# Gates of equal experts summed by adding transfers in memory, in place of a merge on VectorE

## The chip, the cores and the metric

The kernel runs on one core of a Trainium2 chip. Its engines work side by side: TensorE (PE, matmuls; PEld is its weight load), VectorE (DVE), ScalarE (ACT), GpSimd (POOL) and SyncE (SP, which issues transfers). POOL also issues transfers, among them the indirect ones, whose addresses come from a list in on-chip memory. The metric is the device time of one execution in microseconds (us); lower is better.

## The reference, cut to what matters

One layer of a hybrid encoder (state space and stick-breaking heads), then a PEER mixer over 16,384 experts of one neuron each, for 1024 prompt tokens and 32 sample tokens. The change lies in the mixer:

```python
best, flat = lax.top_k(cand, PEER_TOPK)          # 8 heads x 16 experts of each token
expert = row * N_KEYS + col
gate = jax.nn.softmax(best, axis=-1)
act = gelu(einsum('lhkd,ld->lhk', take(u_tab, expert), xr))
out = einsum('lhk,lhkd->ld', gate * act, take(v_tab, expert))
```

Within a head a token's 16 experts differ; two heads of a token may choose the same expert, and then their gates add up.

## The kernel before, in words

For six of the nine token tiles (the dense ones, 768 tokens) the kernel computes the activation of every expert and multiplies it with a matrix of gates that is zero nearly everywhere: `scratch_gates`, 128 key blocks x 128 experts x 768 tokens, in device memory. The other three tiles (sparse) gather 8 KB rows of their chosen experts instead. Four stages matter, each closed by a barrier of all engines:

- `routing_phase`, here **routing**: TensorE runs 80 steps of dense activations (48 matmuls each, names `route_`). Beside it VectorE finds the 128 experts and gates of one tile after another (`tile`). ScalarE has an exponential in each tile, put behind a step of its own by the table `EXP_AT`: VectorE's last part of tile i waits for it. Tiles 0 to 5 are then merged (`merge`): for each of 128 slots one VectorE instruction compares the tile's experts with the slot's and sums the gates that are equal, so that each slot of `routes.merged` holds the full sum for its expert. POOL writes gates to memory (`Scatter.issue`, L1585): one indirect transfer for a slot, 128 single elements of 4 bytes, one per token.
- `hidden_phase`, **hidden**: 46 more steps of TensorE (`hid_`), for which ScalarE and VectorE split the weights; POOL issues gathers of sparse rows (L1632) and between them more scatters; VectorE uses each gathered row twice (L1643, L1666).
- `value_phase`, **pass 1** and **pass 2** of 128 steps (`val_`): pass 1 covers tiles 0 to 2, pass 2 tiles 3 to 5. SP loads values, gates and activations of each step. Ahead of a pass it waits until every scatter of its three tiles has landed; the loads of the pass stand behind that wait.

What sets the order on POOL: 768 scatters, in groups of 16 (one tile, one head), tiles 0 to 2 first. `ROUTE_SCATTERS` says how many belong to routing, `HIDDEN_SCATTERS` = 500 how many are out by the end of hidden; the other 268 are spread over the first 122 steps of pass 1. In routing nothing but two waits holds POOL back: the tile has to be ready, and a group waits for the landing of the tile's group before it. `SCATTER_FROM` only spreads counts over steps, and POOL waits for no step in routing. Gathers and scatters stand in one queue on POOL, in the order of the code.

Of the kernel before, what the change touches and what calls it, by code (L numbers as in the profile page):

```python
# [20 lines left out]
ALU = mybir.AluOpType  # L21
AX = mybir.AxisListType

P = 128
# [34 lines left out]
DENSE_TILES = 6  # L59
# [7 lines left out]
HK = PEER_HEADS * TOPK  # L67
# [6 lines left out]
VB = 4  # L74
ZERO_COLS = 1024
ZERO_DMAS = KEYS * P * DENSE // (P * ZERO_COLS)
SAME_ROWS = 8
EXP_AT = (3, 7, 18, 29, 40, 51, 62, 73, 77)
SCATTER_FROM, ROUTE_SCATTERS = 17, 350
HIDDEN_SCATTERS = 500  # L80
HIDDEN_UNITS, FIRST_PASS_UNITS = 104, 80
FIRST_SPLITS = 40
# [1464 lines left out]
class Routes:  # L1547


    def __init__(self, nc, ctx, consts):  # L1550
        def sb(name, shape, dt=F32):
            return ctx.enter_context(nc.sbuf_tensor(f"routes_{name}", shape, dt))

        self.nc = nc
        self.gate = sb("gate", [P, TILES, HK])
        self.at = sb("at", [P, TILES, HK], U32)
        self.token_ids = sb("token_ids", [P, DENSE_TILES])
        self.merged = sb("merged", [P, DENSE_TILES, HK])
        self.packed_gate, self.packed_at = sb("packed_gate", [P, SAMPLE]), sb("packed_at", [P, SAMPLE], U32)
        self.routed = ctx.enter_context(nc.semaphore("routed"))  # L1560
        self.merged_ready = ctx.enter_context(nc.semaphore("merged_ready"))
        self.packed = ctx.enter_context(nc.semaphore("routes_packed"))
        self.scattered = [ctx.enter_context(nc.semaphore(f"scattered{i}")) for i in range(DENSE_TILES)]


class Scatter:
# [11 lines left out]
    def issue(self, pool, count):  # L1578
        for i, h, k in self.units[self.done:self.done + count]:
            slot = h * TOPK + k  # L1580
            if k == 0:
                pool.wait_ge(self.routes.merged_ready, HK * (i + 1))
                if h:
                    pool.wait_ge(self.routes.scattered[i], 16 * TOPK * h)
            pool.indirect_dma_start(self.t["gates"].rearrange("c r (l o) -> (c r l) o", o=1),  # L1585
                                    bass.IndirectOffsetOnAxis(ap=self.routes.at[:, i, slot:slot + 1], axis=0),
                                    self.routes.merged[:, i, slot:slot + 1], None).then_inc(self.routes.scattered[i], 16)
        self.done += count


# [82 lines left out]
    return [total * (i + 1) // steps - total * i // steps for i in range(steps)]  # L1673


def routing_phase(nc, consts, t, x_hi, x_lo, top_v, top_i, routes, scatter, mixed, zeroed):

    with phase(nc, "route") as (sb, ps, sem, blk):  # L1680
# [4 lines left out]
        best_v, best_i = sb("best_v", [P, PEER_HEADS, TOPK]), sb("best_i", [P, PEER_HEADS, TOPK], U32)  # L1685
        half_i, half = sb("half_i", [P, 2, PEER_HEADS, TOPK], U32), sb("half", [P, 2, HK])
        rows, expert = sb("rows", [P, 2, HK]), sb("expert", [P, DENSE_TILES, HK])
        same = mixed[:, 1, :SAME_ROWS * HK].rearrange("p (s k) -> p s k", s=SAME_ROWS)
        shifted = sb("shifted", [P, PEER_HEADS, TOPK])
        total = sb("total", [P, PEER_HEADS])  # L1690
        early = ReadyHidden(nc, t, sb, ps, sem, x_hi, x_lo, EARLY_RETRIEVE, EARLY_ROUTE)
# [5 lines left out]
        with blk as block:  # L1697
# [41 lines left out]
            def _(dve):  # L1739
# [57 lines left out]
                                            ALU.mult).then_inc(routes.routed, 1)  # L1797
                    held(dve, routes.routed, i + 1, passed)

                def merge(i):  # L1800

                    for slot in range(HK):
                        row = same[:, slot % SAME_ROWS]
                        if i or slot >= SAME_ROWS:
                            dve.wait_ge(routes.merged_ready, HK * i + slot - SAME_ROWS + 1)
                        nc.vector.scalar_tensor_tensor(row, expert[:, i], expert[:, i, slot:slot + 1], routes.gate[:, i],  # L1806
                                                       ALU.is_equal, ALU.mult,
                                                       accum_out=routes.merged[:, i, slot:slot + 1]).then_inc(routes.merged_ready, 1)

                dve.wait_ge(ids_landed, 16)  # L1810
                for i, at in enumerate(ROUTE_ORDER):
                    tile(i, at)
                    if 1 <= i <= DENSE_TILES:
                        merge(i - 1)


def hidden_phase(nc, t, x_hi, x_lo, sparse, scatter, uses):
# [281 lines left out]
def build(nc, t):  # L2099

    with ExitStack() as ctx:
# [9 lines left out]
        mixed = sb("mixed", [P, DC, TOK])  # L2111
# [36 lines left out]
        with ExitStack() as late:  # L2148

            n_hi = late.enter_context(nc.sbuf_tensor("n_hi", [P, DC, TOK], F32R))  # L2150
            n_lo = late.enter_context(nc.sbuf_tensor("n_lo", [P, DC, TOK], F32R))
            with nc.sbuf_tensor("w2_row", [P, D], F32) as w2_row:
                mix_phase(nc, consts, mixed, n_hi, n_lo, w2_row, t)
            with ExitStack() as tops:
                top_v = tops.enter_context(nc.sbuf_tensor("top_v", [P, TILES, HALVES, TOPK], F32))
                top_i = tops.enter_context(nc.sbuf_tensor("top_i", [P, TILES, HALVES, TOPK], F32))
                retrieval_phase(nc, t, n_hi, n_lo, t["w_q"], t["keys"], top_v, top_i, mixed[:, 0, :ZERO_COLS], zeroed)
                routing_phase(nc, consts, t, n_hi, n_lo, top_v, top_i, routes, scatter, mixed, zeroed)
            sparse = Sparse(nc, late, t, routes, mixed)
            uses = spread_evenly(HIDDEN_UNITS, LATE - 2) + [0, 0]  # L2160
            hidden_phase(nc, t, n_hi, n_lo, sparse, scatter, uses)
            value_phase(nc, t, sparse, scatter, routes, mixed, n_hi, n_lo)
# [98 lines left out]
```

## Time and profile before

| | us |
|---|---|
| median of 3 runs | 3716.87 (3714.58 to 3726.5) |
| span of the profiled execution | 3720.5 |
| busy: TensorE / VectorE / ScalarE / POOL | 3348.8 / 2517.4 / 1100.5 / 1810.8 |
| 768 scatters of POOL (L1585), busy | 935.0 |

The shares of busy time are means over stages with different limits, so the profile is read stage by stage, with windows and with the order of time on one engine. An entry in square brackets behind a row is the idle time of the engine just ahead of it, and what ended it. A POOL transfer's duration is POOL's own time for it, not the time until the data has landed. PEclk is the clock granted to TensorE as a share of the full one.

### The profile page before, as it was taken

The numbers are of one execution on the slowest core, as the hardware profiler recorded it, in microseconds if no ns is written. First come the engines' busy times: TensorE is split into PE (matmuls) and PEld (weight loads), VectorE is DVE, ScalarE is ACT, GpSimd is POOL, SyncE is SP. The second block draws the span as 40 slices with busy tenths as digits, with TensorE's granted clock in tenths as the row PEclk, the third lists the DMA queues.
The fourth block names the chain that finished last, engine by engine and source line by source line (L and its number), as shares of the span: only waits on it lengthen the run. The fifth ranks groups of instructions, "written<-read, shape, count | busy, mean of one in ns | idle before, by whom it ended". The sixth has DMA issues, their size and how long they took to land. (4 is left out here: it accounts for less than half of the span.)

```text
span 3720.5 us, 48818 instructions
## 1 busy us (share of the span) xinstructions
PE 3348.8 (90%) x16719; PEld 2852.6 (77%) x16719; DVE 2517.4 (68%) x6029; ACT 1100.5 (30%) x2170; POOL 1810.8 (49%) x1506
## 2 busy tenths in 40 slices
PE   4998778899989989999998999959999987989888
PEld 4998644444779989999998888857887765767776
DVE  4921765344338988777774677639887778989895
ACT  2322233334322211111112222214433334333333
POOL 4881077400041003777771688867888872333320
PEclk9999878798889999999999999989999998999999
DMA  4794079500349235555556899979999989999995
GB/s 174 295 350 189 15 241 315 205 1 1 119 184 406 78 125 172 172 172 172 172 172 204 318 359 341 351 273 372 365 351 355 350 312 355 398 392 400 390 371 177
DMA packets 291089, 945.44 MB, mean 254 GB/s; under 512 B 55456, under 2 KB 156960, under 8 KB 232000
## 3 DMA queue, kind: packets, MB, share of 16 engines
q1 hardware_dynamic: 186240, 457.68, 34.9%
q0 software_dynamic: 102912, 478.63, 34.5%
q10 hardware_dynamic: 1728, 6.49, 0.4%
q8 instruction: 113, 1.85, 0.2%
q14 instruction: 96, 0.79, 0.1%
HBM read 742.76 MB, written 199.45 MB: 253 GB/s over the span
## 5 line engine op out<-in xcount | busy, mean ns | idle before, releaser
L1585 POOL DMA_INDIRECT scratch_gates<-routes_merged,routes_at x768 | 935.0, 1217 | 591.8 <-DVE mixed L1806 321.8
L2034 PE MATMUL val_acc<-n_hi 128*128 128x512 f32 x1536 | 615.9, 401 | 136.5 <-DVE n_lo L2069 132.7
L2036 PE MATMUL val_acc<-n_hi,n_lo 128*128 128x512 f32 x1536 | 608.4, 396 | 0.0
L2035 PE MATMUL val_acc<-n_lo,n_hi 128*128 128x512 f32 x1536 | 608.4, 396 | 0.0
L1632 POOL DMA_INDIRECT sparse_rows<-in_uv_rows,routes_at x256 | 378.5, 1479 | 459.7 <-DVE mixed L1666 342.7
L1643 DVE CUSTOM_DVE_ANT_0 sparse_rows<-sparse_rows,mixed 128x1024 f32<-128x1024 f32 x288 | 351.6, 1223 | 199.6 <-DMA sparse_rows<-in_uv_rows,routes_at 165.3
L2034 PEld LDWEIGHTS val_acc<-n_hi 128*128 128x128 f32 x1536 | 294.5, 192 | 228.8 <-DVE n_lo L2058 149.0
L122 PE MATMUL route_hidden<-n_hi,route_u_both 128*128 128x384 f32 x1280 | 432.6, 338 | 11.4 <-DMA route_u_both<-scratch_u_split 11.4
L123 PE MATMUL route_hidden<-n_lo,route_u_both 128*128 128x384 f32 x1280 | 434.2, 339 | 0.0
L124 PE MATMUL route_hidden<-n_hi,route_u_both 128*128 128x384 f32 x1280 | 432.9, 338 | 0.0
L1666 DVE SCALAR_TENSOR_TENSOR mixed<-sparse_rows,sparse_coef,mixed 128x1024 f32<-128x1024 f32 x288 | 364.6, 1283 | 9.8 <-ACT sparse_coef L1657 9.6
L2036 PEld LDWEIGHTS val_acc<-n_hi,n_lo 128*128 128x128 f32 x1536 | 294.4, 192 | 63.6
L2035 PEld LDWEIGHTS val_acc<-n_lo,n_hi 128*128 128x128 f32 x1536 | 294.9, 192 | 60.0
L2058 DVE TENSOR_TENSOR n_lo<-val_v_raw,n_hi 128x1024 fp32r<-128x1024 f32 x256 | 313.0, 1223 | 31.8 <-ACT n_hi L2006 31.8
L2006 ACT ACTIVATE n_hi<-val_v_raw 128x1024 fp32r<-128x1024 f32 x256 | 268.7, 1050 | 206.6 <-PE val_acc L2036 143.5
L122 PE MATMUL hid_hidden<-n_hi,hid_u_hi 128*128 128x384 f32 x736 | 259.4, 352 | 54.7 <-DVE hid_u_lo L1475 54.5
L123 PE MATMUL hid_hidden<-n_lo,hid_u_hi 128*128 128x384 f32 x736 | 254.9, 346 | 0.0
L124 PE MATMUL hid_hidden<-n_hi,hid_u_lo 128*128 128x384 f32 x736 | 254.0, 345 | 0.0
L122 PEld LDWEIGHTS route_hidden<-n_hi,route_u_both 128*128 128x128 f32 x1280 | 241.2, 188 | 11.7 <-DMA route_u_both<-scratch_u_split 11.7
L1471 ACT ACTIVATE route_hidden_out<-route_hidden 128x384 f32<-128x384 f32 x160 | 78.7, 492 | 565.0 <-PE route_hidden L124 564.9
L124 PEld LDWEIGHTS route_hidden<-n_hi,route_u_both 128*128 128x128 f32 x1280 | 241.4, 189 | 0.0
L123 PEld LDWEIGHTS route_hidden<-n_lo,route_u_both 128*128 128x128 f32 x1280 | 241.2, 188 | 0.0
(293 smaller groups left out, 6305.7 us busy)
## 6 DMA issues: line engine op xcount, KB each, us to landing
val_v_raw<-in_v_rows SPq DMA_DIRECT2D x256, 512.0 KB, 7.2
route_u_both<-scratch_u_split SPq DMA_DIRECT2D x80, 1024.0 KB
scratch_gates<-mixed POOLq DMA_DIRECT2D x96, 512.0 KB, 51.6
val_gate<-scratch_gates SPq DMA_DIRECT2D x256, 192.0 KB, 7.9
val_coef<-scratch_hidden SPq DMA_DIRECT2D x256, 192.0 KB
scratch_u_split<-inproj_u_both POOLq DMA_DIRECT2D x40, 1024.0 KB, 5.1
scratch_u_split<-sb_u_both POOLq DMA_DIRECT2D x40, 1024.0 KB, 5.2
scratch_hidden<-route_hidden_out SPq DMA_DIRECT2D x160, 192.0 KB
```

The source lines that it names most:

```text
L122: nc.tensor.matmul(out, w_hi[:, k, :], x_hi[:, k, tok], start=(k == 0), stop=False)
L123: nc.tensor.matmul(out, w_hi[:, k, :], x_lo[:, k, tok], start=False, stop=False)
L124: last = nc.tensor.matmul(out, w_lo[:, k, :], x_hi[:, k, tok], start=False, stop=(k == DC - 1))
L1585: pool.indirect_dma_start(self.t["gates"].rearrange("c r (l o) -> (c r l) o", o=1), bass.IndirectOffsetOnAxis(ap=self.routes.at[:, i, slot ...
L1632: pool.indirect_dma_start(self.rows[:, n % BUFS], None, self.t["uv_rows"], bass.IndirectOffsetOnAxis(ap=self.index(u, s), axis=0)).then_in ...
L1643: self.nc.vector.tensor_tensor_reduce(row, row, self.x[u], 1.0, 0.0, ALU.mult, ALU.add, self.hidden[:, u, s:s + 1]).then_inc(self.dotted, 1)
L1666: self.nc.vector.scalar_tensor_tensor(self.y[u], self.rows[:, n % BUFS, D:], self.coef[:, u, s:s + 1], self.y[u], ALU.mult, ALU.add).then_ ...
L2006: nc.scalar.activation(v_hi[:, s], v_raw[:, s], ACT.Copy).then_inc(v_split, 1)
L2034: nc.tensor.matmul(out, c_hi[:, s, tok], v_hi[:, s, to], start=(j == 0), stop=False)
L2035: nc.tensor.matmul(out, c_hi[:, s, tok], v_lo[:, s, to], start=False, stop=False)
L2036: last = nc.tensor.matmul(out, c_lo[:, s, tok], v_hi[:, s, to], start=False, stop=(j == KEYS - 1))
L2058: nc.vector.tensor_tensor(v_lo[:, s], v_raw[:, s], v_hi[:, s].bitcast(F32), ALU.subtract).then_inc(v_ready, 1)
```

## The change

`merge`, its buffer `routes.merged` and the semaphore `merged_ready` go. POOL waits for `routed` (the tile's gates, unmerged) and writes each gate with an adding transfer: `compute_op=ALU.add`, the element in memory plus the gate. The groups' order and their waits for landing stay. `EXP_AT` puts the nine exponentials behind steps 3, 8, 13 and so on to 43, where it had 3, 7, 18 and so on to 77. Routing gets 430 scatters in place of 350; hidden keeps the sum of 500, so its part falls from 150 to 70; pass 1 keeps 268. `SCATTER_FROM` goes from 17 to 6.

```diff
-SAME_ROWS = 8
-EXP_AT = (3, 7, 18, 29, 40, 51, 62, 73, 77)
-SCATTER_FROM, ROUTE_SCATTERS = 17, 350
+EXP_AT = (3, 8, 13, 18, 23, 28, 33, 38, 43)
+SCATTER_FROM, ROUTE_SCATTERS = 6, 430
...
             if k == 0:
-                pool.wait_ge(self.routes.merged_ready, HK * (i + 1))
+                pool.wait_ge(self.routes.routed, i + 1)
                 if h:
                     pool.wait_ge(self.routes.scattered[i], 16 * TOPK * h)
             pool.indirect_dma_start(self.t["gates"].rearrange("c r (l o) -> (c r l) o", o=1),
                                     bass.IndirectOffsetOnAxis(ap=self.routes.at[:, i, slot:slot + 1], axis=0),
-                                    self.routes.merged[:, i, slot:slot + 1], None).then_inc(self.routes.scattered[i], 16)
+                                    self.routes.gate[:, i, slot:slot + 1], None,
+                                    compute_op=ALU.add).then_inc(self.routes.scattered[i], 16)
...
-                def merge(i):
-
-                    for slot in range(HK):
-                        row = same[:, slot % SAME_ROWS]
-                        if i or slot >= SAME_ROWS:
-                            dve.wait_ge(routes.merged_ready, HK * i + slot - SAME_ROWS + 1)
-                        nc.vector.scalar_tensor_tensor(row, expert[:, i], expert[:, i, slot:slot + 1], routes.gate[:, i],
-                                                       ALU.is_equal, ALU.mult,
-                                                       accum_out=routes.merged[:, i, slot:slot + 1]).then_inc(routes.merged_ready, 1)
-
                 dve.wait_ge(ids_landed, 16)
                 for i, at in enumerate(ROUTE_ORDER):
                     tile(i, at)
-                    if 1 <= i <= DENSE_TILES:
-                        merge(i - 1)
```

On VectorE in routing, from the end of tile 1 into tile 2, before:

```order
L1791 RECIPROCAL route_total<-route_total 128x8
L1793 SCALAR_TENSOR_TENSOR routes_at<-route_expert,routes_token_ids 128x128
L1796 TENSOR_TENSOR routes_gate<-route_shifted,route_total 128x128
L1806 SCALAR_TENSOR_TENSOR mixed,routes_merged<-route_expert,routes_gate 128x128 x128
L1753 TENSOR_TENSOR route_wide_buf<-top_v 128x2048
L1757 MAX route_best_v<-route_wide_buf 128x8 x8
```

and now:

```order
L1788 RECIPROCAL route_total<-route_total 128x8
L1790 SCALAR_TENSOR_TENSOR routes_at<-route_expert,routes_token_ids 128x128
L1793 TENSOR_TENSOR routes_gate<-route_shifted,route_total 128x128
L1750 TENSOR_TENSOR route_wide_buf<-top_v 128x2048
L1754 MAX route_best_v<-route_wide_buf 128x8 x8
```

The 128 merges of tile 0 that stood between the two tiles are gone, and so are those of tiles 1 to 5 behind the tiles that follow them.

On POOL from routing into hidden, before:

```order
L1585 DMA scratch_gates<-routes_merged,routes_at 12582912x1 x350
L1697 UNCONDITIONAL_BRANCH
L108 ISA
L1844 UNCONDITIONAL_BRANCH
L1632 DMA sparse_rows<-in_uv_rows,routes_at 128x2048 x8
L1585 DMA scratch_gates<-routes_merged,routes_at 12582912x1 x3
L1632 DMA sparse_rows<-in_uv_rows,routes_packed_at 128x2048
L1632 DMA sparse_rows<-in_uv_rows,routes_at 128x2048
L1585 DMA scratch_gates<-routes_merged,routes_at 12582912x1 x3
```

and now:

```order
L1582 DMA scratch_gates<-routes_gate,routes_at 12582912x1 x430
L1694 UNCONDITIONAL_BRANCH
L107 ISA
L1829 UNCONDITIONAL_BRANCH
L1630 DMA sparse_rows<-in_uv_rows,routes_at 128x2048 x8
L1582 DMA scratch_gates<-routes_gate,routes_at 12582912x1
L1630 DMA sparse_rows<-in_uv_rows,routes_packed_at 128x2048
L1630 DMA sparse_rows<-in_uv_rows,routes_at 128x2048
L1582 DMA scratch_gates<-routes_gate,routes_at 12582912x1 x2
```

80 scatters moved ahead of the barrier, and between the gathers of hidden one or two stand where three or four stood.

## Rows read from the trace of the kernel before

**Rows 1.** Page, part 4: the chain that ended last, by line.

```profile
POOL scratch_gates L1585 9%; DMA val_coef<-scratch_hidden 5%; POOL sparse_rows L1632 3%; DVE n_lo L2058 2%; DVE mixed L1666 2%; DVE sparse_rows L1643 1%; PE val_acc L2034 1%; PE val_acc L2036 1%; PE val_acc L2035 1%; DVE val_coef L2064 1%; DVE n_lo L2069 1%; DMA out_y<-val_y 0%; SPq L1985 0%; SPq L1982 0%; DVE val_y L1956 0%
```

**Rows 2.** Windows: routing, hidden, pass 1; PE, PEld, DVE, ACT, POOL.

```profile
1335.00:2013.00 678.00, 677.18 (x3840) 676.86 (x3840) 502.22 (x2242) 104.64 (x187) 383.85 (x350) 1.00 0.55 169
2020.00:2498.00 478.00, 409.80 (x2208) 403.48 (x2208) 304.39 (x360) 124.15 (x347) 362.03 (x260) 0.93 0.90 331
2500.00:3071.00 571.00, 530.33 (x2286) 434.89 (x2286) 452.83 (x618) 220.44 (x414) 444.18 (x345) 0.96 0.96 350
```

**Rows 3.** POOL in order of time, at the ends of its three scatter stretches.

```profile
1446.47 2.26 POOL L1585 DMA_INDIRECT scratch_gates<-routes_merged,routes_at  x1 [316.03 <-DVE mixed L1806]
...
1953.40 0.96 POOL L1585 DMA_INDIRECT scratch_gates<-routes_merged,routes_at  x1 [0.30 <-issue]
2020.34 0.99 POOL L1632 DMA_INDIRECT sparse_rows<-in_uv_rows,routes_at  x1 [65.97 <-DMA routes_packed_at<-routes_at]
...
2489.20 0.97 POOL L1585 DMA_INDIRECT scratch_gates<-routes_merged,routes_at  x1 [0.30 <-issue]
...
3069.05 0.97 POOL L1585 DMA_INDIRECT scratch_gates<-routes_merged,routes_at  x1 [0.30 <-issue]
```

**Rows 4.** SP's transfers in order of time, where pass 2 begins.

```profile
3039.16 0.44 SPq L1988 DMA_DIRECT2D val_coef<-scratch_hidden  x1
3071.37 0.33 SPq L1982 DMA_DIRECT2D val_v_raw<-in_v_rows  x1
```

**Rows 5.** TensorE in order of time: the first matmul of pass 2.

```profile
3083.14 0.76 PE L2034 MATMUL val_acc<-n_hi 128*128 128x512 f32 x1 [21.11 <-DVE n_lo L2069]
```

**Rows 6.** POOL scatters, groups by line: routing, hidden, pass 1 in turn.

```profile
L1585 POOL DMA_INDIRECT scratch_gates<-routes_merged,routes_at x350 | 383.9, 1097 | 440.1 <-DVE mixed L1806 321.8 <-issue 109.5 <-DMA scratch_gates<-routes_merged,routes_at 8.8
...
L1585 POOL DMA_INDIRECT scratch_gates<-routes_merged,routes_at x150 | 207.9, 1386 | 59.6 <-issue 45.1 <-DMA scratch_gates<-routes_merged,routes_at 14.5
...
L1585 POOL DMA_INDIRECT scratch_gates<-routes_merged,routes_at x268 | 343.2, 1281 | 92.1 <-issue 81.6 <-POOLq L108 10.5
```

**Rows 7.** POOL in order of time: a scatter in routing beside a merge.

```profile
1606.92 1.06 POOL L1585 DMA_INDIRECT scratch_gates<-routes_merged,routes_at  x1 [0.30 <-issue]
```

**Rows 8.** VectorE groups by line, of routing: the merge.

```profile
L1806 DVE SCALAR_TENSOR_TENSOR mixed<-route_expert,routes_gate 128x128 f32<-128x128 f32 x768 | 210.5, 369 | 1.3 <-DVE routes_gate L1796 1.1
...
L1806 DVE DVE_READ_ACCUMULATOR mixed<-route_expert,routes_gate 128x1 f32 x768 | 80.4, 105 | 0.0
```

**Rows 9.** VectorE in order of time: tiles 0 and 1 of routing.

```profile
1375.36 0.29 DVE L1796 TENSOR_TENSOR routes_gate<-route_shifted,route_total 128x128 f32<-128x128 f32 x1
...
1390.50 0.29 DVE L1767 TENSOR_TENSOR route_shifted<-route_best_v 128x128 f32<-128x128 f32 x1
...
1410.10 0.28 DVE L1796 TENSOR_TENSOR routes_gate<-route_shifted,route_total 128x128 f32<-128x128 f32 x1
```

**Rows 10.** ScalarE in order of time: first and last step of routing.

```profile
1346.68 0.49 ACT L1471 ACTIVATE route_hidden_out<-route_hidden 128x384 f32<-128x384 f32 x1 [3.72 <-PE route_hidden L124]
...
2012.44 0.49 ACT L1471 ACTIVATE route_hidden_out<-route_hidden 128x384 f32<-128x384 f32 x1 [3.72 <-PE route_hidden L124]
```

**Rows 11.** POOL groups by line, of the whole span: direct transfers.

```profile
L1531 POOL DMA_DIRECT2D scratch_u_split<-inproj_u_both x40 | 22.8, 569 | 11.9 <-POOL inproj_u_both L1544 11.9
...
L1527 POOL DMA_DIRECT2D mixed<-in_peer_u x40 | 21.6, 541 | 0.5 <-issue 0.5
```

**Rows 12.** TensorE in order of time: the last matmul of hidden.

```profile
2476.53 0.34 PE L124 MATMUL hid_hidden<-n_hi,hid_u_lo 128*128 128x384 f32 x1
```

**Rows 13.** Waits in hidden: who, for whom, total, times, longest.

```profile
DVE sparse_rows L1643 <- DMA sparse_rows<-in_uv_rows,routes_at: 107.3, 45, 7.6
...
PE hid_hidden L122 <- DVE hid_u_lo L1475: 54.5, 15, 13.3
```

**Rows 14.** Windows of 100 us: pass 1 with scatters, pass 2 without.

```profile
2600.00:2700.00 100.00, 100.00 (x442) 82.78 (x442) 89.17 (x122) 42.21 (x82) 81.31 (x62) 1.00 1.00 367
3300.00:3400.00 100.00, 93.94 (x391) 74.50 (x390) 92.54 (x127) 39.74 (x85) 34.57 (x21) 0.97 1.02 400
```

More of the change, by code:

```diff
@@ L1557, in __init__ @@
         self.token_ids = sb("token_ids", [P, DENSE_TILES])
-        self.merged = sb("merged", [P, DENSE_TILES, HK])
         self.packed_gate, self.packed_at = sb("packed_gate", [P, SAMPLE]), sb("packed_at", [P, SAMPLE], U32)
         self.routed = ctx.enter_context(nc.semaphore("routed"))
-        self.merged_ready = ctx.enter_context(nc.semaphore("merged_ready"))
         self.packed = ctx.enter_context(nc.semaphore("routes_packed"))
@@ L1673, in spread_evenly, with routing_phase @@
     return [total * (i + 1) // steps - total * i // steps for i in range(steps)]
-def routing_phase(nc, consts, t, x_hi, x_lo, top_v, top_i, routes, scatter, mixed, zeroed):
+def routing_phase(nc, consts, t, x_hi, x_lo, top_v, top_i, routes, scatter, zeroed):
     with phase(nc, "route") as (sb, ps, sem, blk):
@@ L1687, in routing_phase @@
         rows, expert = sb("rows", [P, 2, HK]), sb("expert", [P, DENSE_TILES, HK])
-        same = mixed[:, 1, :SAME_ROWS * HK].rearrange("p (s k) -> p s k", s=SAME_ROWS)
         shifted = sb("shifted", [P, PEER_HEADS, TOPK])
@@ L2157, in build @@
                 retrieval_phase(nc, t, n_hi, n_lo, t["w_q"], t["keys"], top_v, top_i, mixed[:, 0, :ZERO_COLS], zeroed)
-                routing_phase(nc, consts, t, n_hi, n_lo, top_v, top_i, routes, scatter, mixed, zeroed)
+                routing_phase(nc, consts, t, n_hi, n_lo, top_v, top_i, routes, scatter, zeroed)
             sparse = Sparse(nc, late, t, routes, mixed)
```

## The prediction

> **What bounds the kernel now.** I began with the page's chain, since it says which work ended last: its largest single line is POOL's scatter, with POOL's gathers not far behind [rows 1]. Then the windows by stage, each read for the engine that has no time to spare. In routing TensorE is busy for 677.18 of 678 us at full clock, and POOL for 383.85 [rows 2]. In hidden and pass 1 TensorE falls short (409.80 of 478, 530.33 of 571) at a granted clock of 0.93 and 0.96. POOL looks free there, too (362.03 and 444.18 busy), but its order of time shows 0.30 us of issue ahead of every transfer [rows 3], which is not counted as busy: 150 scatters at 1.386 [rows 6] and 110 gathers fill hidden, and in pass 1 some 346 transfers at about 1.28 to 1.31 plus 0.30 make 550 of 571 us. POOL is full in both.
>
> The handover from pass 1 to pass 2 shows what that costs. POOL's last scatter starts at 3069.05 [rows 3]. SP, which waits for its landing, issued nothing from 3039.16 to 3071.37 [rows 4], and TensorE then stands for 21.11 us until 3083.14 [rows 5]. So whatever POOL's time for a scatter becomes, pass 1 pays for it 268 times. Hidden ends the same way, smaller: TensorE's last matmul is at 2476.53 [rows 12], POOL's last scatter at 2489.20 [rows 3]. Routing is the other way round: POOL is through at 1954.4, TensorE's last step at 2012.9 [rows 3, 10].
>
> **The merge that goes.** 768 compare instructions of 0.369 us and as many reads of 0.105 free 291 us of VectorE in routing [rows 8]. VectorE isn't the bound there, so this is worth nothing by itself. It has two side effects. A tile's gates are ready when the tile is: 1375.65 for tile 0 [rows 9], where POOL started at 1446.47 [rows 3], so POOL starts 71 us earlier. And a scatter beside a merge takes 1.06 us against 0.96 alone [rows 7, 3].
>
> **The moved exponentials.** A step of routing is (2012.44 - 1346.68)/79 = 8.43 us [rows 10], so one exponential every 5 steps gives a tile 42 us. VectorE's tile takes 1410.10 - 1375.36 = 35 us and has the maxima that ScalarE waits for after 15 us [rows 9]. ScalarE therefore doesn't wait and TensorE isn't held: nothing. If that cover were gone, TensorE's 80 steps would pay, since ScalarE empties its accumulators.
>
> **The 80 scatters that move.** In routing 350 scatters took 1446.47 to 1954.4, 1.45 us each with their waits. Without merges beside about half of them I take 1.40: 430 x 1.40 = 602, from 1376 to 1978, which leaves 35 us under TensorE's end. At today's price the move is hidden. In hidden POOL loses 80 of 260 transfers, 80 x (1.386 + 0.30) = 135 us, and the gathers come out sooner. What is late next is TensorE: 46 steps of 8.43 are 388 us, and it needs some 7 us to start, against 457 from 2020 to 2477 [rows 3, 12]. So at most 62 us come back, and about 10 more of POOL's tail. Of TensorE's wait 54.5 us are for VectorE's weight split, which stands behind VectorE's 107.3 us of waiting for gathers [rows 13]. The transfer engines are already at 0.90 there [rows 2], so some of that waiting stays. I take **-45**, between -15 and -72.
>
> **The add, which the trace doesn't show.** Call e what it adds to POOL's time for one scatter. The lower end is 0: the list and the elements are the same. Below 0 is excluded, since an adding write does all that a plain one does, and VectorE's absence is counted above. The upper end is a second indexed pass of 128 elements: 0.97 us, what a scatter or a gather takes when nothing disturbs POOL [rows 3]. Between the two, the memory's element must be read before it can be written, which gives POOL 128 more addresses to lay out. A direct transfer of 128 rows costs POOL 0.54 in all, and twice the bytes 0.57 [rows 11]; part of 0.54 is the cost of any transfer. I take half of it, **e = 0.27**, as that row is the nearest to 128 more addresses without a second list. The sum:
>
> - Routing: 430 x 0.27 = 116 on POOL, less the 35 us of slack: +81. The barrier makes all engines wait for it.
> - Hidden: -45; POOL's 180 transfers at 1.69 and 70 x 0.27 make 323 us, below TensorE's 388.
> - Pass 1: POOL is the bound, 268 x 0.27 = +72.
> - Waits for landing between groups: three in routing cost 8.8 us [rows 6]. There are about six places where a tile's groups follow each other; a landing a microsecond longer makes 6 us. Counted at nothing.
>
> 81 - 45 + 72 = +108. The profiled execution has a span of 3720.5 and the median is 3716.87; I add the difference to the median: **3825**.
>
> The Trainium skill (DMA: Bandwidth & Descriptors, Rules for kernel authors) says that an accumulating transfer reads its destination and writes it later, with nothing to hold the bytes between, and that the earlier one's semaphore has to be awaited. No run here shows it yet; the kept waits between groups are what it asks for, and by it the added read is real, as in the sum above, where a write that only carried a mark would give 3672.
>
> **The rivals.**
>
> *Faster, e below about 0.08.* POOL may lay out the second address beside the first, at no time of its own. For it: an indexed gather (0.99) and an indexed scatter (0.96) cost the same [rows 3], though the list is on the reading side in one and on the writing side in the other, and doubled bytes add only 0.03 to a direct transfer [rows 11]. Against it: an index costs 0.97 - 0.54 = 0.43 us, so addresses aren't free. Then routing is hidden, pass 1 as before and hidden gives its 45: 3717 - 45 = 3672 (3645 to 3700). The point where it tips: 698 e - 35 = 45, e = 0.115 us, an eighth of a scatter. The Trainium skill (GPSIMD Engine Reference, When to use GPSIMD) has a pair of POOL's cores do this work, one for reads, one for writes; by that rule the second set of reads might fit under the longer half, e near 0 and 3672, and the equal price of gather and scatter agrees with it.
>
> *Slower by far, e near 0.97.* The adding scatter costs two indexed passes. Routing 430 x 0.97 - 35 = 382, pass 1 260, hidden -40: 3717 + 602 = 4319. For it: the destination's addresses come from the list too, and the price of a list is in the rows. Against it: it would need the two passes one after the other.
>
> *No change: the transfer engines pay.* In pass 1 with scatters the engines are full (1.00) at 367 GB/s; in pass 2 without, they are full (1.02) at 400 [rows 14]. 62 POOL transfers in that window, some 48 of them scatters (62 x 268/346), cost 8% of 100 us: 0.17 us of all engines each. If the add doubles that and POOL pays nothing, pass 1 gets 268 x 0.17 = +46 against hidden's -45: 3718. With e = 0.27 this lies beside POOL's 72 and adds little.
>
> *The change doesn't do what it says*: a group that waits for landings could hold POOL so long that 430 aren't out by routing's end; this acts as a larger e and is in the range.
>
> **How the numbers follow.** The forecast (e between 0.15 and 0.6: 3742 to 4060) gets 0.42, the far slower case 0.13, the faster one 0.34. The transfer engines and an e around the tipping point get 0.11, nearly all of it within 0.3% (11 us), which is about what a measurement of this kernel can tell from no change. So faster 0.34, same 0.10, slower 0.56. The forecast's own range is 3742 to 4060. Both signs hold much, so the range goes from 3650, where hidden gives 67 and e is nothing, to 4200, where e is 0.8 (routing 309, pass 1 214, hidden -40): below and above it I leave about a tenth each.
>
> **What would show it.** The scatter's mean in routing: 1.0 to 1.05 means the faster rival, 1.3 the forecast, 1.9 the far slower one. The first scatter should start near 1376. TensorE's last step of routing should stay near 2013; the first gather of hidden, today 2020.34 [rows 3], should come near 2100 by the forecast and near 2020 by the faster rival. The stretch of hidden should shrink from 478 to about 435. Pass 1 should grow from 571 to about 640, with SP's gap and TensorE's stall ahead of pass 2 longer than 32 and 21 us. If POOL's scatters are as short as before and pass 1 is longer, the transfer engines have paid. The forecast is wrong if routing ends where it ended: then e is under 0.1. It is also wrong if hidden doesn't shrink though POOL has fewer transfers there: then the gathers' landing bound it, not their issue.

## The result, and the profile after

The changed kernel takes 4001.27 us (median; 3998.1 to 4002.24), the kernel before 3717.86 us (3714.58 to 3726.5) beside it: a ratio of 1.0753, 95% interval 1.0731 to 1.0775. It is slower by 283 us, where 108 were forecast. The profiled execution has a span of 4000.4 us, 279.9 more than that of before.

The page of the changed kernel, first its busy times, then TensorE and POOL in 40 slices of 100 us with TensorE's granted clock and the transfer engines' share, the POOL queue's packets, and the scatters' group (the code has moved up: the scatter is line 1582 now, the gather 1630):

```profile
PE 3376.0 (84%) x16719; PEld 2865.6 (72%) x16719; DVE 2312.6 (58%) x4493; ACT 1098.2 (27%) x2170; POOL 2199.2 (55%) x1506
...
PE   5998699899899899999910699979888785978898
...
POOL 4870187000130178888878678768888885323320
PEclk9999687789899999999965799989899887999999
DMA  4793188102393377777722799999999987999995
...
q0 software_dynamic: 188928, 478.63, 37.6%
...
L1582 POOL DMA_INDIRECT scratch_gates<-routes_gate,routes_at x768 | 1322.4, 1722 | 505.5 <-DVE routes_gate L1793 245.9
```

Two things stand out. TensorE has a hole from some 2020 to 2240 us (the digits 1 and 0), in which its granted clock falls to 0.5, its lower level of 1.2 GHz; and the mean scatter takes 1722 ns. The groups of before had means of 1097, 1386 and 1281 ns [rows 6].

Windows by stage (length; busy time of PE, PEld, DVE, ACT, POOL; granted clock; transfer engines' share; GB/s): TensorE's part of routing, the stretch in which only POOL works, hidden, pass 1, pass 2:

```profile
1335.00:2013.00 678.00, 671.20 (x3807) 671.20 (x3808) 295.39 (x710) 103.64 (x185) 521.67 (x321) 0.99 0.71 171
2020.00:2228.00 208.00, 0.00 (x0) 0.00 (x0) 0.00 (x0) 0.00 (x0) 165.14 (x107) 0.51 0.23 1
2228.00:2637.00 409.00, 389.71 (x2208) 389.39 (x2208) 305.43 (x360) 123.50 (x347) 302.89 (x180) 0.98 1.01 387
2637.00:3350.00 713.00, 568.20 (x2286) 457.36 (x2286) 452.64 (x618) 218.62 (x414) 586.52 (x346) 0.89 0.92 280
3350.00:4000.00 650.00, 564.35 (x2326) 441.38 (x2326) 540.32 (x743) 252.23 (x500) 164.86 (x101) 0.95 0.93 355
```

Against [rows 2], hidden has shrunk from 478 to 409 us, pass 1 has grown from 571 to 713, and between routing and hidden stands a stretch of 208 us in which TensorE, VectorE and ScalarE do nothing. (In pass 1 TensorE is also busy for longer, 568.20 us against 530.33 for the same 2286 matmuls, at a granted clock of 0.89 against 0.96. That lies in the shadow of POOL, whose busy time there grew from 444.18 to 586.52 us, by as much as the passes in the table below.) POOL in order of time at its first scatter and at the end of that stretch, and the first matmul of hidden:

```profile
1383.11 3.11 POOL L1582 DMA_INDIRECT scratch_gates<-routes_gate,routes_at  x1 [245.85 <-DVE routes_gate L1793]
...
2221.38 1.55 POOL L1582 DMA_INDIRECT scratch_gates<-routes_gate,routes_at  x1 [0.30 <-issue]
2223.24 1.55 POOL L1582 DMA_INDIRECT scratch_gates<-routes_gate,routes_at  x1 [0.30 <-issue]
2232.92 1.01 POOL L1630 DMA_INDIRECT sparse_rows<-in_uv_rows,routes_at  x1 [8.12 <-POOLq L107]
...
2238.15 0.69 PE L121 MATMUL hid_hidden<-n_hi,hid_u_hi 128*128 128x384 f32 x1 [219.19 <-DVE hid_u_lo L1474]
```

A scatter that nothing disturbs now takes 1.55 us, with 0.30 of issue ahead of it as in [rows 3], where it took 0.96 or 0.97. The first gather of hidden, at 2020.34 in [rows 3], starts at 2232.92, and TensorE has stood for 219.19 us. The row names VectorE's weight split as the releaser, but that split stood behind the barrier, which waited for POOL.

POOL's scatters by line, in windows of those four stages in turn (routing, stall, hidden, pass 1; a few lie at the seams), and at the end its gathers of pass 1 after and before:

```profile
L1582 POOL DMA_INDIRECT scratch_gates<-routes_gate,routes_at x325 | 528.4, 1626 | 356.6 <-DVE routes_gate L1793 245.9 <-issue 101.5 <-DMA scratch_gates<-routes_gate,routes_at 9.3
...
L1582 POOL DMA_INDIRECT scratch_gates<-routes_gate,routes_at x106 | 164.7, 1554 | 39.7 <-issue 33.1 <-DMA scratch_gates<-routes_gate,routes_at 6.5
...
L1582 POOL DMA_INDIRECT scratch_gates<-routes_gate,routes_at x70 | 133.2, 1903 | 21.3 <-issue 21.3
...
L1582 POOL DMA_INDIRECT scratch_gates<-routes_gate,routes_at x268 | 497.6, 1857 | 88.2 <-issue 81.4 <-POOLq L107 6.8
L1630 POOL DMA_INDIRECT sparse_rows<-in_uv_rows,routes_at x70 | 79.9, 1141 | 41.3 <-issue 20.7 <-DVE mixed L1664 20.6
...
L1632 POOL DMA_INDIRECT sparse_rows<-in_uv_rows,routes_at x70 | 91.6, 1309 | 42.4 <-DVE mixed L1666 21.3 <-issue 21.1
```

Only 325 of the 430 are out when TensorE has done its steps. In the stall the mean is the undisturbed 1554 ns, and beside the loads of hidden and pass 1 it is 1.86 to 1.90 us.

The end of pass 1, SP's, POOL's and TensorE's rows:

```profile
3300.52 0.43 SPq L1973 DMA_DIRECT2D val_coef<-scratch_hidden  x1
3349.55 0.33 SPq L1967 DMA_DIRECT2D val_v_raw<-in_v_rows  x1
...
3346.41 1.55 POOL L1582 DMA_INDIRECT scratch_gates<-routes_gate,routes_at  x1 [0.30 <-issue]
...
3360.90 0.76 PE L2019 MATMUL val_acc<-n_hi 128*128 128x512 f32 x1 [34.00 <-DVE n_lo L2054]
```

SP's gap is 49 us in place of 32 [rows 4], TensorE's stall 34.0 in place of 21.11 [rows 5].

To see where the 279.9 us of the spans came from, I cut each span at five instants: the first and the last eviction of TensorE's steps in routing, the first and the last matmul of hidden, and the first gate load of pass 1. The pieces, in us, for the two kernels and nine of those told of below, from the first and last starts of these groups:

| kernel | ahead of routing | TensorE's routing | to hidden | hidden's matmuls | to pass 1 | both passes | span |
|---|---|---|---|---|---|---|---|
| before | 1342.5 | 669.9 | 13.3 | 450.5 | 26.6 | 1217.7 | 3720.5 |
| after | 1349.1 | 669.9 | 219.1 | 389.1 | 13.4 | 1359.8 | 4000.4 |
| plain_writes | 1335.4 | 670.0 | 13.1 | 389.5 | 14.5 | 1217.7 | 3640.2 |
| add_only | 1352.2 | 670.0 | 134.1 | 501.9 | 32.1 | 1357.5 | 4047.8 |
| moved_only | 1353.8 | 815.6 | 13.3 | 389.9 | 13.6 | 1215.4 | 3801.6 |
| scatters_430 | 1344.5 | 670.0 | 72.1 | 389.0 | 13.4 | 1218.0 | 3707.0 |
| scatters_390 | 1335.8 | 669.9 | 17.7 | 391.4 | 20.6 | 1215.0 | 3650.4 |
| add_330 | 1353.0 | 670.0 | 21.9 | 536.9 | 37.2 | 1362.7 | 3981.7 |
| merge_first | 1344.3 | 670.0 | 17.4 | 389.2 | 13.8 | 1216.4 | 3651.1 |
| merge_first_540 | 1340.8 | 669.9 | 17.3 | 388.5 | 18.3 | 1170.0 | 3604.8 |
| merge_first_570 | 1337.6 | 669.9 | 17.4 | 425.9 | 21.8 | 1167.8 | 3640.4 |

After less before: 6.6 ahead of routing, which the change doesn't touch and which differs from one execution to the next, 0 in TensorE's routing, +205.8 in the stall, -61.4 and -13.2 in hidden and behind it, +142.1 in the passes: 279.9.

### The profile page after: what moved, and what is told of

Its sections match the earlier page's. It is cut to its first block and busy times, and to the rows that moved or that the text cites. A ratio compares the mean times of both kernels' runs of the same rounds, so it can differ in the third digit from the quotient of the medians.

```text
span 4000.4 us, 47282 instructions
## 1 busy us (share of the span) xinstructions
PE 3376.0 (84%) x16719; PEld 2865.6 (72%) x16719; DVE 2312.6 (58%) x4493; ACT 1098.2 (27%) x2170; POOL 2199.2 (55%) x1506
## 3 DMA queue, kind: packets, MB, share of 16 engines
q0 software_dynamic: 188928, 478.63, 37.6%
## 5 line engine op out<-in xcount | busy, mean ns | idle before, releaser
L1582 POOL DMA_INDIRECT scratch_gates<-routes_gate,routes_at x768 | 1322.4, 1722 | 505.5 <-DVE routes_gate L1793 245.9
L2019 PE MATMUL val_acc<-n_hi 128*128 128x512 f32 x1536 | 632.5, 412 | 227.1 <-DVE n_lo L2054 223.0
L2020 PE MATMUL val_acc<-n_lo,n_hi 128*128 128x512 f32 x1536 | 620.7, 404 | 0.0
L2021 PE MATMUL val_acc<-n_hi,n_lo 128*128 128x512 f32 x1536 | 618.9, 403 | 0.0
L121 PE MATMUL hid_hidden<-n_hi,hid_u_hi 128*128 128x384 f32 x736 | 250.4, 340 | 219.2 <-DVE hid_u_lo L1474 219.2
L1664 DVE SCALAR_TENSOR_TENSOR mixed<-sparse_rows,sparse_coef,mixed 128x1024 f32<-128x1024 f32 x288 | 363.5, 1279 | 21.9 <-ACT sparse_coef L1655 21.3
L2020 PEld LDWEIGHTS val_acc<-n_lo,n_hi 128*128 128x128 f32 x1536 | 303.4, 198 | 61.7
L121 PEld LDWEIGHTS hid_hidden<-n_hi,hid_u_hi 128*128 128x128 f32 x736 | 138.9, 189 | 219.5 <-DVE hid_u_lo L1474 219.5
```

The source lines that it names most:

```text
L121: nc.tensor.matmul(out, w_hi[:, k, :], x_hi[:, k, tok], start=(k == 0), stop=False)
L1664: self.nc.vector.scalar_tensor_tensor(self.y[u], self.rows[:, n % BUFS, D:], self.coef[:, u, s:s + 1], self.y[u], ALU.mult, ALU.add).then_ ...
L2019: nc.tensor.matmul(out, c_hi[:, s, tok], v_hi[:, s, to], start=(j == 0), stop=False)
L2020: nc.tensor.matmul(out, c_hi[:, s, tok], v_lo[:, s, to], start=False, stop=False)
L2021: last = nc.tensor.matmul(out, c_lo[:, s, tok], v_hi[:, s, to], start=False, stop=(j == KEYS - 1))
```

## The experiments

**Theory A**: an adding scatter holds POOL some 0.58 us longer, and all of the loss follows from that. **Theory B**: the moved scatters and exponentials, or the missing merges, cost the time. **Theory C**: the transfer engines pay, since the add moves more packets (the POOL queue's 188,928 were 102,912, so 112 more for each of 768 scatters). **Theory D**: the add is bearable, and 430 was only too many for routing.

**plain_writes: everything but the add.**

```
-                                    self.routes.gate[:, i, slot:slot + 1], None,
-                                    compute_op=ALU.add).then_inc(self.routes.scattered[i], 16)
+                                    self.routes.gate[:, i, slot:slot + 1], None).then_inc(self.routes.scattered[i], 16)
```

> The changed kernel with one thing undone: a scatter writes its gates plainly, without the add (so where one token reaches an expert through two heads, the last gate stands and not the sum). Numbers, moved exponentials, missing merges stay as changed. Theory A (the add holds POOL 0.58 us longer per scatter, and all 283 us come from that): 430 scatters at 0.97 + 0.30 = 1.27 to 1.35 us from 1383 end at 1930 to 1965, under TensorE's routing; hidden keeps its 70 us gain; pass 1 is back near 571: 3640 to 3670. Theory B (the moved scatters and exponentials or the missing merges cost the time, not the add): near 4001. Theory C (the transfer engines pay for 128 small packets in place of 16): the same as A in time, but POOL's scatter would be as long as with the add.

Measured: 3642.87 us, 0.981 of before (0.9781 to 0.984). POOL's scatters by line, in the window of routing and in that of pass 1, and POOL's handover to hidden:

```profile
L1582 POOL DMA_INDIRECT scratch_gates<-routes_gate,routes_at x430 | 462.2, 1075 | 411.7 <-DVE routes_gate L1792 245.1 <-issue 138.0 <-DMA scratch_gates<-routes_gate,routes_at 28.5
...
L1582 POOL DMA_INDIRECT scratch_gates<-routes_gate,routes_at x267 | 343.7, 1287 | 81.5 <-issue 81.5
...
2013.31 0.99 POOL L1629 DMA_INDIRECT sparse_rows<-in_uv_rows,routes_at  x1 [15.17 <-DMA routes_packed_at<-routes_at]
```

All 430 are out 15 us ahead of hidden's first gather, and the passes take 1217.7 us, to a tenth what they took before. The scatters are short again, so the form of the write sets their length: A holds, and C's sign, scatters as long as with the add, isn't there. B alone can't be: with the same numbers and without merges the kernel is faster than before. The add costs 4001 - 3643 = 358 us in this schedule, and the rest of the change brought 75.

**add_only: nothing but the add, on the kernel before.**

```
-                                    self.routes.merged[:, i, slot:slot + 1], None).then_inc(self.routes.scattered[i], 16)
+                                    self.routes.merged[:, i, slot:slot + 1], None,
+                                    compute_op=ALU.add).then_inc(self.routes.scattered[i], 16)
```

> The kernel before with the add alone: its 768 scatters of merged gates add in place of writing, 350 in routing as before (so an expert that a token reaches through two heads counts its merged gate twice). Theory A: routing 350 x 0.58 = 203 less some 60 of slack behind POOL's last scatter, +140; hidden 150 x 0.58, +87; pass 1 +141, as in the changed kernel: 3718 + 368 = 4086, between 4050 and 4110. Theory B: near 3718. Theory C (the transfer engines pay, 0.45 less 0.17 us of all of them per scatter, and POOL pays only where they are full): routing nothing, hidden and pass 1 418 x 0.28 = +117: 3835.

Measured: 4047.98 us, 1.088 of before (1.084 to 1.092); the profiled span is 327.3 longer. The table has it piece by piece: +120.8 in the stall (140 expected), +51.4 and +5.5 in hidden (87 expected), +139.8 in the passes (141 expected). A's places are right, though the time lies 2 us under its range. Hidden was over-estimated by 30, and POOL's scatters by line, in the window from 2156 to 2692 us, show the place (two of the 152 lie at a seam):

```profile
L1585 POOL DMA_INDIRECT scratch_gates<-routes_merged,routes_at x152 | 271.6, 1787 | 65.6 <-issue 45.4 <-DMA scratch_gates<-routes_merged,routes_at 11.9 <-POOLq L108 8.3
```

A plain scatter takes 1.386 us in hidden [rows 6], an adding one 1.787: the add costs 0.40 there, and 150 x 0.40 is 60, close to the 57 measured. Why it costs less beside hidden's loads than alone stays open. C's 3835 is out: with 350 in routing a stall of 134 us appears, in which the transfer engines move next to nothing (0 GB/s, at a share of 0.23).

**four_forms: prices side by side.** The scatters of a group take one of four forms, by `h % 4`:

```
+            if h % 4 == 0:    # at[:, ...], gate[:, ...], compute_op=ALU.add
+            elif h % 4 == 1:  # at[:, ...], gate[:, ...]
+            elif h % 4 == 2:  # at[:64, ...], gate[:64, ...], compute_op=ALU.add
+            else:             # at[:64, ...], gate[:64, ...]
```

> Prices side by side: the changed kernel, in which the heads 0 and 4 add from 128 partitions, 1 and 5 write plainly from 128, 2 and 6 add from 64, 3 and 7 write plainly from 64 (so half of the tokens get no gates from four heads, and some sums are overwritten). If POOL's price of the add goes with the elements (two addresses for each): plain 0.97 and 0.50 to 0.75 us for 128 and 64, add 1.55 and 0.8 to 1.05, the difference halves to 0.29. If it is a fixed price of the adding form: the difference is 0.58 for both. If POOL is only held by its queue or by the transfer engines: the first adding scatters of a group, with the queue empty, take 0.97.

POOL's instructions of the four lines within routing (min/median/max in ns), in the order above:

```profile
L1585 POOL DMA_INDIRECT scratch_gates<-routes_gate,routes_at x96: 1549/1559/3099, 1372.3 to 1932.1; - x96
...
L1588 POOL DMA_INDIRECT scratch_gates<-routes_gate,routes_at x96: 954/958/2970, 1409.2 to 1960.1; - x96
...
L1591 POOL DMA_INDIRECT scratch_gates<-routes_gate,routes_at x96: 1418/1422/3526, 1434.9 to 1991.4; - x96
...
L1594 POOL DMA_INDIRECT scratch_gates<-routes_gate,routes_at x89: 892/897/3035, 1468.0 to 2008.8; - x89
```

The add costs 1.549 - 0.954 = 0.595 us for 128 elements and 1.418 - 0.892 = 0.526 for 64. Half of the elements save 0.07 of it; a straight line through these two points, which is as much as they allow, leaves 0.46 that doesn't depend on the elements. The price lies close to the fixed one of the expectation, and far from one that goes with the elements (0.29). The plain scatter is of the same kind: 64 elements fewer save 0.06 of 0.95. POOL is not merely held by a full queue now and then, either: of the 96 adding scatters none took less than 1.549 us. The time, 3789.05 us in one run, lies between those of the plain and the adding kernel.

**direct_add: adding without a list.** In retrieval, behind the transfers that clear the gates:

```
+                for c in range(16):
+                    pool.dma_start(t["probe"][c], zeros[:, c:c + 1]).then_inc(probed, 16)
+                pool.wait_ge(probed, 16 * 16)
+                for c in range(16):
+                    pool.dma_start(t["probe"][c], zeros[:, c:c + 1], accum_op=ALU.add).then_inc(probed, 16)
+                pool.wait_ge(probed, 16 * 32)
```

> The price of adding without a list: the changed kernel, with 32 more direct transfers of 128 single elements on POOL in retrieval, where POOL has no other work, to a tensor of their own: 16 that write, then 16 that add. Theory A1 (adding itself costs POOL a fixed 0.5 us, list or no list): 0.5 to 0.6 us for a write, 1.0 to 1.2 for an add. Theory A2 (adding costs only where the addresses come from a list): both 0.5 to 0.6. The kernel's own time stays within 10 us of 4001.

POOL in order of time (start, length, instruction, count), and the adds by line (min/median/max in ns, first and last start):

```profile
1119.36 8.48 POOL L1311 DMA_DIRECT2D scratch_probe<-mixed  x16
1232.90 0.90 POOL L1314 DMA_DIRECT2D scratch_probe<-mixed  x1 [105.07 <-issue]
1234.49 13.15 POOL L1314 DMA_DIRECT2D scratch_probe<-mixed  x15 [0.68 <-issue]
...
L1314 POOL DMA_DIRECT2D scratch_probe<-mixed x16: 852/3039/5584, 1232.9 to 1242.1; - x16
```

A direct write takes 8.48/16 = 0.53 us, the price of [rows 11]. The first add, with POOL's queue empty ahead of it, takes 0.90, and the shortest of the others 0.852. Those 15 overlap: they start 0.54 us apart, as the writes do, but end 0.88 apart, and their records grow to 5.6 us. From 1236 to 1248 us the transfer engines are busy at some 0.8, so the 15 alone don't say whether POOL or the transfers set their pace; that the 16 writes kept to 0.54 beside transfer engines at 1.03 speaks for POOL, without settling it. By the first add, then, adding without a list costs POOL about 0.37 us more: under the 0.5 that A1 expected. A2 doesn't fit it, and some 60% of the scatter's 0.59 is there with no list. This rests on one undisturbed record. The kernel's time, 3992.32 us in one run, is within the 10 us allowed.

**moved_only: the new numbers with the merges kept.**

```
-EXP_AT = (3, 7, 18, 29, 40, 51, 62, 73, 77)
-SCATTER_FROM, ROUTE_SCATTERS = 17, 350
+EXP_AT = (3, 8, 13, 18, 23, 28, 33, 38, 43)
+SCATTER_FROM, ROUTE_SCATTERS = 6, 430
```

> The kernel before with the change's numbers alone: 430 scatters in routing from step 6, exponentials every 5 steps; merges and plain writes stay. Theory A: POOL starts near 1446 as before, since the merges of tile 0 have to be ready; 430 scatters at 1.45 us end near 2070, 55 us behind TensorE, or near 2020 if the moved exponentials let the merges come sooner; hidden gains 45 to 70: 3650 to 3710. Theory B: slower than before by most of the 283 us, 3900 to 4000.

Measured: 3796.23 us, 1.021 of before (1.018 to 1.0239): slower by 78, a miss for both. TensorE's waits of the whole span (total, times, longest), and ScalarE's exponential of tile 2 in order of time:

```profile
PE route_hidden L122 <- ACT route_hidden_out L1471: 131.9, 6, 25.6
...
1548.96 0.31 ACT L1724 ACTIVATE route_shifted<-route_shifted 128x128 f32<-128x128 f32 x1 [29.85 <-DVE route_shifted L1767]
```

TensorE's routing takes 815.6 us in place of 669.9. With merges between the tiles VectorE has a tile's maxima too late, ScalarE stands at the exponential (157.5 us in 6 waits, the longest 29.85), no accumulator is emptied, and TensorE stops. In the changed kernel the same places cost nothing, because the merges are gone; hidden still gains its 61 us here.

**scatters_430 and scatters_390: the scatters moved alone**, exponentials where they were:

```
-SCATTER_FROM, ROUTE_SCATTERS = 17, 350
+SCATTER_FROM, ROUTE_SCATTERS = 17, 430     (390 in the other)
```

> The kernel before with 430 scatters in routing and nothing else: exponentials, merges, plain writes as they were. It splits the 78 us that the moved numbers alone lost. If the exponentials lost them (TensorE waits 132 us for ScalarE there): TensorE's routing ends near 2013 again; POOL's 430 from 1446 at 1.27 to 1.45 end between 1992 and 2070, hidden's TensorE takes 390 in place of 451: 3645 to 3710. If the 80 moved scatters lost them (transfers in the way of the loads): TensorE's routing ends late again, and the time is 3780 to 3800.

> The same with 390 in routing, so half of the 80 moved scatters, which end under TensorE's routing (350 end at 1954; 40 more at 1.27 to 1.45 end between 2005 and 2013). Hidden then has 110 scatters: at 150 its matmuls took 451 us, at 70 they take 390. Theory A: hidden's gain is some 30 to 60, 3655 to 3690. If hidden's gain comes only once all 80 are gone: 3718.

Measured: 3709.69 us with 430, 0.9977 of before (0.9963 to 0.9991), and 3652.55 with 390, 0.9827 (0.9802 to 0.9851). TensorE's routing is back at 670.0, so the exponentials had lost it. With 430 and a start at 1448.5, POOL's last scatters run past TensorE's end, and the stall ahead of hidden is 72.1 us; with 390 it is 17.7. Hidden's matmuls take 391.4 us with 110 scatters and 389.0 with 70, against 450.5 with 150: nearly all of the gain is there once 40 have left, which was more than expected (3652.55 lies 2 us under the range), and the other 40 bring 2 us.

**add_330: fewer adding scatters in routing.**

```
-SCATTER_FROM, ROUTE_SCATTERS = 6, 430
+SCATTER_FROM, ROUTE_SCATTERS = 6, 330
```

> The changed kernel with 330 adding scatters in routing in place of 430, the other 100 in hidden. Theory A (the price of the add is POOL's and can't be moved away): 330 x 1.86 end near 2015 and TensorE's stall of 219 us shrinks to some 10; hidden gets 170 scatters: 150 took 502 us in the kernel with the add alone, 70 took 389, so some 530; 4001 - 208 + 140 = 3930, between 3900 and 3980. Theory D (the add is bearable, and only the count of 430 was wrong): hidden takes the 100 scatters nearly free, as its 110 gathers mostly wait for VectorE: 3790 to 3830.

Measured: 3971.98 us, 1.0671 of before (1.0647 to 1.0696). The stall shrinks from 219.1 to 21.9, and hidden's matmuls grow from 389.1 to 536.9, with 24 us more behind them. Of the 197 us saved in the stall 29 are left in the time, so D is out: the price is POOL's, and moving the scatter from routing into hidden only moves where it is paid.

**merge_first, merge_first_540, merge_first_570: candidates without the add.** On the kernel before, a tile's merges follow that tile, POOL waits for the 16 of a group, and the exponentials stand at or behind the steps at which VectorE has the maxima; the second and third move scatters of pass 1 into hidden by `HIDDEN_SCATTERS` of 540 and 570 in place of 500:

```
-EXP_AT = (3, 7, 18, 29, 40, 51, 62, 73, 77)
-SCATTER_FROM, ROUTE_SCATTERS = 17, 350
+EXP_AT = (3, 14, 25, 37, 48, 60, 71, 75, 79)
+SCATTER_FROM, ROUTE_SCATTERS = 6, 430
...
-                pool.wait_ge(self.routes.merged_ready, HK * (i + 1))
+                pool.wait_ge(self.routes.merged_ready, HK * i + TOPK * (h + 1))
...
-                    if 1 <= i <= DENSE_TILES:
-                        merge(i - 1)
+                    if i < DENSE_TILES:
+                        merge(i)
```

> A candidate to beat both: plain writes of merged gates as before, but VectorE merges a tile right behind that tile, and POOL waits for the 16 merges of a group, not for the 128 of a tile, so it starts near 1384 in place of 1446; 430 scatters in routing; exponentials at steps 3, 14, 25, 37, 48, 60, 71, 75, 79, each at or behind the step at which VectorE (35 us a tile, 61 its merges) has the maxima. Theory A (the add alone costs the time; moving 80 scatters is a gain if POOL starts early and ScalarE doesn't wait): 430 x 1.40 from 1384 end near 1990; the rest as with plain writes: 3640 to 3665, 0.98 of before. If VectorE is late with a tile, ScalarE holds TensorE as in the kernel with the moved numbers alone, by up to 25 us a tile: 3660 to 3730.

> The kernel with early merges and 430 scatters in routing, and 40 of pass 1's 268 moved into hidden (110 there, as in the kernel with 390 in routing, whose hidden matmuls took 391 us). It asks what bounds pass 1 with plain writes. If POOL does (268 scatters and 78 gathers fill it): pass 1 loses up to 40 x 1.6 = 64 us of POOL's time, and the time is 3595 to 3625. If the transfer engines do (share 0.96 there), the scatters' packets are only a small part: 3640 to 3653.

> The same with 70 moved into hidden, so 140 there. If POOL bounds pass 1 until TensorE's 527 us are reached: another 30 x 1.6 = 48 us off pass 1 at most, of which some 20 are left to gain, against hidden's longer matmuls (150 scatters took 451 us, 110 took 391), +25 to +45: 3600 to 3650. If hidden stays at 391: 3575 to 3610.

Measured: merge_first 3652.71 us, 0.9818 of before (0.9799 to 0.9837); merge_first_540 **3621.12 us, 0.9746 (0.9723 to 0.977)**; merge_first_570 3643.67, 0.9806 (0.9777 to 0.9834). The first starts its scatters at 1383.0 and gets all 430 under TensorE's routing. (Its exponentials stand later than they need to: a tile's merges take 35 us, not the 61 of the expectation, and VectorE waits 164.0 us for ScalarE, which costs nothing here.) The second shows what bounds pass 1: with 40 scatters fewer there, the passes lose 46.4 us (1216.4 to 1170.0), some 1.2 us for each. The window of pass 1 in merge_first_540:

```profile
2435.00:2960.00 525.00, 512.95 (x2255) 424.66 (x2256) 454.49 (x618) 221.41 (x414) 411.38 (x304) 0.98 1.01 380
```

TensorE is now busy for 512.95 of 525 us, and the transfer engines are at 1.01; 30 scatters fewer (the third) take only 2.2 us more off the passes, while hidden's matmuls stretch by 37. So the third loses 23 us to the second, which is the fastest of the kernels here and keeps the full sums.

## Why the prediction was right or wrong

**What bounds the kernel: right in the main.** POOL's time for a scatter was said to be paid 268 times in pass 1, and the passes grew by 142.1 us, 0.53 for each. In the window of pass 1 POOL is busy for 586.52 us, and 346 issues of 0.30 make 104 more, 690 of 713. In hidden "full" was a little too much: POOL waited there for 33 us, 18.3 for VectorE and 14.5 for landings. Scatters taken out of pass 1 bring it down until TensorE is full (merge_first_540).

**The price of the add: the step that failed.** I put e at 0.27 us, half of a direct transfer's time [rows 11]; it is 0.59 for the scatter (four_forms), so the scatter's mean in routing is 1.63 us, between the 1.3 named as the forecast's sign and the 1.9 of the far slower case. Two premises fell. I took the price to go with 128 more addresses: four_forms shows that half the elements change it by only 0.07, and the rest is paid for each instruction. And I took a direct transfer as the nearest row for an added set of addresses: direct_add's first add shows that the add costs a direct transfer some 0.37 as well, so the row named a price without the add, and half of it had nothing to do with the thing asked. No row of before bounded e more closely than 0 to 0.97, and the measured value is 0.6 of the way up; so the likeliest case should not have stood on that row.

**Routing: +81 forecast, +205.8 measured,** nearly all by e. 430 x 0.595 = 256 less the 35 us of slack would be 221. It came about a little differently. From 1383.1 to 2224.8 POOL took 1.96 us a scatter; in plain_writes 430 took from 1369.4 to 1998.1, 1.46 each, and not the 1.40 that I assumed: a plain one takes 1.075 us on average, 0.954 alone, and POOL waits 28.5 us for landings, against 15.8 with the add. So 430 scatters differ by 213 us, 0.495 each, and the slack under TensorE's end (2005.9 in plain_writes) is 8 us, not 35: 213 - 8 = 205.

**Hidden: -45 forecast, -74.6 measured** (61.4 + 13.2), just past the -72 that I had called the cap. I kept some of TensorE's waiting because the transfer engines were at 0.90 [rows 2]; they went to 1.01 and the waiting went away. Hidden's matmuls take 388.5 to 391.4 us whenever 110 plain scatters or fewer lie there, 426 with 140 and 451 with 150: POOL's count held them, and the landings did not.

**Pass 1: +72 forecast, +142.1 measured,** by e alone: the 268 scatters keep POOL busy for 497.6 us against 343.2 [rows 6], 154 more or 0.58 each. The other 12 us are POOL's as well: its 78 gathers of pass 1 got shorter, the 70 of the lines shown from 1.309 to 1.141 us each, and its whole busy time in the window grew from 444.18 [rows 2] to 586.52, by 142.3.

**What cost nothing.** The moved exponentials: TensorE's routing takes 669.9 us in both traces, right, and the price named for a lost cover is shown by moved_only (146 us). The waits for landing: POOL waits 15.8 us for them in the whole run, right. The merges themselves, worth nothing: VectorE's routing falls from 502.22 us [rows 2] to 295.39 and TensorE's does not move. (That is 207 us, not the 291 that I added up: a merge follows the one before it by 0.27 us, so compares and reads overlap.) The start near 1376: 1383.1, of which 6.6 lie ahead of routing.

**The rivals.** The faster case tipped at e = 0.115 and gave 3672 at e = 0. The runs show both ends: plain_writes is the kernel at e = 0, at 3643. That it lies 29 us under my number is the -45 that should have been -75. The Trainium skill (GPSIMD Engine Reference, When to use GPSIMD) has a pair of cores emit a transfer's read and write descriptors, by which I let the added reads fit under the other half's time; the trace doesn't bear that inference out, with 1.55 against 0.96 us, and doesn't show the pair itself. The transfer engines do pay: in the stall, where nothing else moves, the window shows them 0.23 busy for 107 scatters, 0.23 x 208/107 = 0.45 us of all sixteen for each, against 0.17 estimated for a plain one. But they don't bind: their share in pass 1 is 0.92 with the add and was 0.96 [rows 2] without. The far slower case (e near 0.97) is out, and the measured e lies at the upper edge of the forecast's own case (0.15 to 0.6).

With e = 0.595 and nothing else changed, the working gives 221 - 45 + 159 = +335, and the measured sum is +280: the places and signs held, the size of e did not, and the smaller terms were off by 15 in routing, 30 in hidden and 17 in pass 1, all three towards too slow (the 6.6 us ahead of routing are in the measured sum). The range of 3650 to 4200 held the time because it took in e up to 0.8, not because a row had shown e.

## What to carry to other kernels

Ask what a new form of an instruction costs per instruction before asking what it costs per element, and when no row shows the form, keep the chances spread between its bounds rather than on a row that only resembles it. An engine that is 55% busy can still be the one that everything waits for: multiply a price per instruction by the count in each stage where that engine is full, and check the stage's slack with issue and disturbances counted. When a step is moved earlier, look at who produces what it waits for; the same nine places for the exponentials cost nothing in one kernel and 146 us in another.

## What the runs showed of the hardware

- An indexed transfer of single elements on POOL is nearly all fixed price between 64 and 128 elements: 0.892 and 0.954 us when writing, 1.418 and 1.549 when adding, with 0.30 of issue ahead of each (four_forms).
- Adding raises the packets of a 128-element scatter by 112 (in the trace's packet records, 16 of 32 bytes become 128 of 4) and keeps the transfer engines busy at 0.23 while they move 1 GB/s; the Trainium skill (DMA: Bandwidth & Descriptors, Rules for kernel authors) says that an accumulate reads its destination and writes it later. The added packets fit that; no run here shows the read by itself.
- Adding costs time with no list, too: 0.53 us a direct write, 0.90 the one add that stood alone (direct_add). What takes this time stays open; no row shows it.
